# A fused encoder layer: segment 0's q by weight load, filler matmuls, 1.4 groups a pair late on, and four x tiles turned by DMA

## The chip, the cores and the metric

One Trainium2 chip, all 8 of its cores, one program on each. Each core computes 2048 of the 16384 tokens and reads 128 more tokens on either side; the cores do not talk to each other. The time is the device time of the slowest core in microseconds. Three runs of the kernel before gave 314.85, 314.3 and 313.61 us: median 314.3 us.

## The reference

One layer of a hybrid encoder, with x of 16384 x 1024 in float32:

```python
h = rmsnorm(x, pre_norm_g)
q, k, v, g_a, u_p, g_p = split(h @ w_in)          # widths 512 128 128 512 512 512
a = banded_attention(q, k, v, rel_bias, sink) * silu(g_a)      # 8 heads of 64, 2 kv heads, |i-j| <= 128
p = multiscale_pool(u_p, pool_w, pool_scale) * silu(g_p)       # windows 2 4 8 16, then 128x128 maps
x = x + rmsnorm(concat(a, p) @ w_out, post_norm_g)
```

The attention works in blocks of 128 queries, each against its own 128 keys and 128 on either side, with a bias from a bucket table and a sink logit per head. Multiplying by the gains of the first norm is folded into w_in when it is converted to bf16.

## The kernel before, in words

A core has 18 x tiles of 128 tokens (16 of its own and one on either side), cut into 4 segments of 512 tokens. One list, ORDER, holds tokens such as `("q", s, c)`; every engine's program walks through this same list and issues its own part of each token, so an engine never changes the order of its instructions. Semaphores order the engines against one another.

An x tile e goes through these tokens. `xq`: sum of squares (L775 on ScalarE; tiles 1, 3 and 5 at L850 on VectorE). `xr`: the reciprocal root, two small instructions on GpSimd (L976, L978). `xs`: scaling to bf16 into one of two buffers xb (L857 on VectorE for tiles 0 to 9, L995 on GpSimd for 10 to 17). `xt`: eight 128x128 transposes on TensorE into a PSUM bank (L640) and one copy by VectorE into hT (L864), a ring of 12 tiles. Buffer xb is free for tile e+2 when TensorE has turned tile e.

`cast` tokens convert w_in, in 18 jobs of 512 KB in the order kv (jobs 0 and 1), q (2 to 5), u, ga, gp; half of a job is done by ScalarE (L787), half by GpSimd (L972). SyncE issues the loads (L541, L550) in the order of use through 6 slots and 10 early buffers. The bias table B is made of 512-wide rows: TensorE, a copy on ScalarE (L779, after the sum of squares of tile 0), a DMA to a scratch in HBM, and two DMAs back in a skewed view (L600, L601), issued after `xs` of tile 3.

`k`, `v`, `q`, `u`, `ga`, `gp` are groups of 8 matmuls over the model dimension into one of 5 PSUM banks (L650, L659, L671). A group of q waits until all of q's weights are cast. `qk` is a pair of heads of one query block: 64 pairs in all. For a pair TensorE makes two score tiles (L695), VectorE adds the bias and takes the maximum (L898), ScalarE takes the exponential (L828), the result is turned (`pt` on TensorE at L705 for the first 12 pairs and the last 4, otherwise `dt`, a transposing DMA of 128x768 at L584 on SyncE's queue), and four pairs later `pv` multiplies by v (L718). After a block come `on` (L921) and `ot` (L726, L928). `wa` and `yt` are the pooling sums (GpSimd L1046 to L1057, VectorE L885), `post` and `pp` its map. `oh` is half of the output product of a token tile (L751, 8 matmuls), followed by its norm (L834, L982, L984), `of` (L947), the residual `rs` (L1079) and the store.

Around the 64 pairs the planner `make_order` deals out the groups: per pair `work` grows by WORK = 1.6, and each group placed takes 1. At this rate the last groups ahead of tile 12's output product are placed with the 56th pair; tile 12's two `oh` follow with the 58th, tile 13's with the 62nd, and tiles 14 and 15 come behind the last pair. x tiles 14 to 17 are turned with pairs 35 to 39.

Of the kernel before, what the change touches and what calls it, by code (L numbers as in the profile page):

```python
# [10 lines left out]
ALU = mybir.AluOpType  # L11
# [3 lines left out]
D = 1024  # L15
# [15 lines left out]
RING_HT = 12  # L31

# [35 lines left out]
def make_order():  # L68
# [36 lines left out]
    x_next, x_scale, x_turn = 10, [], []  # L105
# [57 lines left out]
    for i, pair in enumerate(pairs):  # L163
# [26 lines left out]
        work += WORK  # L190
# [101 lines left out]
for tok_ in ORDER:  # L292
    _n += {"xt": 1, "k": 1, "v": 1, "q": 1, "ga": 1, "gp": 1, "u": 1, "uh": 1, "qk": 2, "pt": 1, "pv": 1, "ot": 1, "post": 1, "oh": 1}.get(tok_[0], 0)
    GROUP[tok_] = _n
# [27 lines left out]
for tok_ in ORDER:  # L322
    if tok_[0] == "oi" or tok_[0] in ("k", "v", "q", "u", "uh", "ga", "gp", "post", "oh", "xt", "ot", "pt") and ("oi",) + tok_[1:] not in PLACE:
        if tok_[0] == "oi":
            tok_ = ("oh",) + tok_[1:]
# [86 lines left out]
dve_zero dve_sq dve_xb dve_hT dve_gate dve_uh dve_sc dve_pT dve_res dve_rden dve_on dve_cat dve_yT dve_post dve_out dve_rc  # L412
pool_ident pool_small pool_tab pool_edge pool_rc pool_poolw pool_mneg pool_bias pool_cast pool_wout pool_xb pool_uc pool_win
pool_e8 pool_ey pool_res pool_r0 pool_rstd pool_r2 pool_rstd2""".split() + [f"ld{i}" for i in range(NSLOT)] + [f"lw{i}" for i in range(EARLY)] + [f"sp_pT{i}" for i in range(NPT)] + ["oh0", "oh1"]


def build_nc():
# [69 lines left out]
    sqd = P[:].rearrange("p a b -> p (a b)")[:, 0:1024]  # L487
# [47 lines left out]
    def sp_program():  # L535
# [23 lines left out]

        def store(t):  # L560
# [17 lines left out]
        for tok in ORDER:  # L578
            if tok[0] == "dt":
# [4 lines left out]
                sp.dma_start_transpose(out=PT[:, (n - 1) % NPT, :, :], in_=P[:, (n - 1) % 3, 32:800]).then_inc(sig[TURNED[n][0]], 16)  # L584
            if tok[0] == "st":
# [6 lines left out]
            elif tok in LOAD_NO and tok[0] != "rs":  # L592
# [5 lines left out]
                if tok == ("xs", B_AT):  # L598
                    sp.wait_ge(sig["scr"], 16)
                    sp.dma_start(out=B[:, 0:4, 0:384], in_=bass.AP(tab_scr.tensor, 0, [[1, 128], [512, 4], [1, 384]])).then_inc(sig["hank0"], 16)  # L600
                    sp.dma_start(out=B[:, 4:8, 1:385], in_=bass.AP(tab_scr.tensor, 4 * 512, [[1, 128], [512, 4], [1, 384]])).then_inc(sig["hank1"], 16)  # L601
                if tok == ("xs", U_AT):
# [11 lines left out]
    def pe_program():  # L614
# [530 lines left out]
```

## Time and profile before

| | us |
|---|---|
| median of three runs | 314.3 |
| the profiled execution | 312.23 |
| its span, core 0 (the slowest) | 311.0 |
| spans of the other cores | 306.7 to 309.0 |
| TensorE busy on core 0 | 265.2 |
| VectorE, ScalarE, GpSimd busy | 183.5, 174.2, 147.9 |

The span runs from a core's first to its last instruction. The profiled execution took 1.2 us more than its span. A busy share says nothing of what bounds a stretch; the clock granted to TensorE changes how long its instructions take.

### The profile page before, as it was taken

Reading aid. Unit: us, or ns where it says so; the run is one execution under the profiler, and the core shown is the slowest. Engines: PE = TensorE matmul, PEld = TensorE weight load, DVE = VectorE, ACT = ScalarE, POOL = GpSimd, SP = SyncE. Lnnn points to the kernel's source line nnn. Section 1 sums busy time; section 2 is a strip of 40 time slices with the busy share of each in tenths; the row PEclk is TensorE's granted clock in tenths of the full one; section 3 lists DMA queues with packets and bytes.
Section 4 is the critical chain, followed back from the end, with each engine's and each line's share of the span. In section 5 each row is a group of like instructions: output and inputs, shape, how many; then the busy total and the mean of one; then the engine's idle time right before and its main releaser. Section 6 shows DMA issues by size and latency. Waiting matters only on the chain.

```text
span 311.0 us, 7391 instructions; the slowest of 8 cores (306.7 to 311.0 us)
## 1 busy us (share of the span) xinstructions
PE 265.2 (85%) x1970; PEld 137.7 (44%) x1970; DVE 183.5 (59%) x456; ACT 174.2 (56%) x447; POOL 147.9 (48%) x202
## 2 busy tenths in 40 slices
PE   0447899998868999799999989999999897959780
PEld 0225354554434444345675556545444342324330
DVE  0462055326947786777455758865758685573553
ACT  1423265776754658665676676766666573553320
POOL 1362128225762488855254588331378431550322
PEclk9999599999999999999999999999999999887687
DMA  5999999144473669799956259878272947271013
GB/s 158 330 296 329 245 306 291 56 131 141 139 209 132 172 160 191 199 178 288 224 104 171 61 140 275 228 122 187 53 188 51 213 106 133 82 158 67 0 67 135
DMA packets 55050, 52.22 MB, mean 168 GB/s; under 512 B 40506, under 2 KB 43068, under 8 KB 55012
## 3 DMA queue, kind: packets, MB, share of 16 engines
q1 hardware_dynamic: 54176, 51.65, 64.1%
q8 instruction: 17, 0.28, 0.4%
q10 hardware_dynamic: 836, 0.12, 0.3%
q14 instruction: 21, 0.17, 0.2%
HBM read 33.92 MB, written 8.40 MB: 136 GB/s over the span
## 4 chain that ended last, share of the span: by engine, by line
PE 76%; DVE 7%; issue 6%; POOL 4%; DMA 2%; ACT 2%; ACTq 0%; DVEq 0%; POOLq 0%
PE ring L671 34%; PE ring L751 18%; PE sS L695 6%; PE ob L718 5%; PE ring L650 3%; PE ring L659 3%; DMA sb_upT<-onehot 2%; PE ring L640 2%; PE ring L705 2%; DVE sb_os L947 2%; PE ring L726 1%; DVE sb_onorm L921 1%; ACT sb_Win_b L787 1%; POOL sb_rstd L978 1%; PE ring L736 1%
## 5 line engine op out<-in xcount | busy, mean ns | idle before, releaser
L671 PE MATMUL ring<-sb_hT,sb_Win_b 128*128 128x512 bf16 (+4 forms) x640 | 123.2, 342 | 8.4 <-ACT sb_Win_b L787 6.5
L898 DVE CUSTOM_DVE_ANT_0 sb_sc<-sS,sb_B 128x385 f32<-128x385 f32 x128 | 66.7, 555 | 60.5 <-PE sS L695 48.1
L828 ACT ACTIVATE sb_P<-sb_sc,sb_nm 128x385 bf16<-128x385 f32 x128 | 77.8, 609 | 43.0 <-DVE sb_nm L898 41.8
L671 PEld LDWEIGHTS ring<-sb_hT,sb_Win_b 128*128 128x128 bf16 x640 | 56.3, 99 | 57.6 <-issue 13.9
L751 PE MATMUL ring<-sb_Wout_b,sb_G 128*128 128x512 bf16 x256 | 65.1, 401 | 7.0 <-DVE sb_os L947 4.5
L1079 POOL TENSOR_TENSOR sb_os<-sb_os,sb_slots 128x1024 f32<-128x1024 f32 (+1 forms) x16 | 35.5, 2221 | 19.2 <-DVE sb_os L947 19.2
L751 PEld LDWEIGHTS ring<-sb_Wout_b,sb_G 128*128 128x128 bf16 x256 | 24.5, 102 | 34.8 <-issue 13.1
L834 ACT ACTIVATE sb_junk<-ring 128x512 bf16<-128x512 f32 x32 | 18.9, 592 | 29.7 <-PE ring L751 29.7
L1046 POOL TENSOR_TENSOR sb_ta<-sb_upT 128x527 f32<-128x527 f32 x16 | 17.5, 1092 | 26.8 <-DVE sb_yT L885 9.3
L982 POOL TENSOR_SCALAR sb_r<-sb_ms 128x1 f32<-128x1 f32 x16 | 4.8, 302 | 48.3 <-ACT sb_junk L834 47.7
L947 DVE SCALAR_TENSOR_TENSOR sb_os<-ring,sb_rstd,sb_gpost 128x512 f32<-128x512 f32 x32 | 22.5, 745 | 7.5 <-POOL sb_rstd L984 7.5
L695 PE MATMUL sS<-sb_kT,sb_qT 64*128 64x384 bf16 x128 | 25.4, 338 | 1.6 <-DVE sb_nm L898 1.4
L718 PE MATMUL ob<-sb_v,sb_PT 128*128 128x64 bf16 x384 | 22.8, 198 | 3.9 <-DVE sb_onorm L921 3.6
L807 ACT ACTIVATE sb_tt<-ring 128x512 f32<-128x512 f32 x32 | 18.8, 590 | 11.1 <-PE ring L671 11.0
L864 DVE COPY sb_hT<-ring 128x1024 bf16<-128x1024 bf16 x18 | 12.4, 687 | 20.2 <-PE ring L640 20.2
L828 ACT ACTIVATION_READ_ACCUMULATOR sb_P<-sb_sc,sb_nm 128x1 f32 x128 | 23.9, 187 | 0.0
L718 PEld LDWEIGHTS ob<-sb_v,sb_PT 128*128 128x128 bf16 x384 | 15.7, 100 | 15.6 <-issue 15.4
L874 DVE SCALAR_TENSOR_TENSOR sb_G<-sb_tt,ring 128x512 bf16<-128x512 f32 x32 | 21.6, 682 | 0.0
L976 POOL TENSOR_SCALAR sb_r<-sb_ms 128x1 f32<-128x1 f32 x18 | 4.6, 254 | 33.8 <-ACT sb_junk L775 24.2
L640 PE MATMUL ring<-sb_ident,sb_xb 128*128 128x128 bf16 x144 | 12.6, 238 | 6.6 <-DVE sb_xb L857 5.7
L801 ACT ACTIVATE sb_qT<-ring 128x512 bf16<-128x512 f32 x16 | 9.5, 596 | 14.7 <-PE ring L671 14.6
L695 PEld LDWEIGHTS sS<-sb_kT,sb_qT 64*128 64x128 bf16 x128 | 7.1, 93 | 22.6 <-issue 20.2
(84 smaller groups left out, 312.0 us busy)
## 6 DMA issues: line engine op xcount, KB each, us to landing
sb_slots<-x_ext SPq DMA_DIRECT2D x34, 512.0 KB, 5.0
y<-sb_os SPq DMA_DIRECT2D x14, 512.0 KB, 5.3
sb_slots<-w_in SPq DMA_DIRECT2D x8, 512.0 KB, 11.6
sb_slots<-w_out SPq DMA_DIRECT2D x8, 512.0 KB, 4.5
sb_Wout_b<-w_in SPq DMA_DIRECT2D x4, 512.0 KB, 14.6
sb_G<-w_in SPq DMA_DIRECT2D x4, 512.0 KB, 15.0
sb_B<-tab_scr SPq DMA_DIRECT2D x2, 768.0 KB, 19.2
sb_os<-w_in SPq DMA_DIRECT2D x2, 512.0 KB, 11.9
```

The costliest lines, as they stand in the source:

```text
L640: m = pe.transpose(out=bank_b(tok)[:, dk, :], in_=xb[:, e % 2, dk * 128:(dk + 1) * 128], identity=ident[:])
L671: m = pe.matmul(bank(tok)[:, off:off + m_], lhsT=Win_b[:, dk, wcol:wcol + 128], rhs=hT[:, dk, col:col + m_], start=(dk == 0), stop=(dk == 7))
L695: m = pe.matmul(sS[:, g, 1 - g:385 - g], lhsT=qT[s % 2][64 * g:64 * g + 64, c, (b % 4) * 128:(b % 4 + 1) * 128], rhs=kT[64 * g:64 * g + 64 ...
L718: m = pe.matmul(ob[:, h * 64:(h + 1) * 64], lhsT=PT[:, (n - 1) % NPT, 3 * g + j, :], rhs=v[:, b + j, 64 * g:64 * g + 64], start=(j == 0), ...
L751: m = pe.matmul(bank(tok), lhsT=lhs, rhs=Wout_b[:, ek, half * 512:(half + 1) * 512], start=(ek == 0), stop=(ek == 7))
L807: act.activation(out=tt[:, (n - 1) % 2, :], in_=bank(tok), func=AF.Tanh, scale=0.5).then_inc(sig["act_tanh"], 1)
L828: act.activation(out=P[:, (n - 1) % 3, 31 + 385 * g:416 + 385 * g], in_=sc[:, g, :], func=AF.Exp, bias=nm[:, g:g + 1], scale=-1.0, accum_o ...
L834: act.activation(out=junk[:, 0:512], in_=bank(tok), func=AF.Square, scale=1.0 / 32.0, accum_out=ms2[:, t, half:half + 1]).then_inc(sig["ac ...
L874: dve.scalar_tensor_tensor(out=G[s % 2][:, c + (4 if which == "gp" else 0), :], in0=tt[:, (n - 1) % 2, :], scalar=1.0, in1=bank(tok[1:]), ...
L898: dve.tensor_tensor_reduce(out=sc[:, g, :], in0=sS[:, g, 0:385], in1=B[:, 4 * g + c, ::-1], scale=-1.0, scalar=3e38, op0=ALU.add, op1=ALU. ...
L947: dve.scalar_tensor_tensor(out=os_[:, t % 2, cols], in0=bank(("oh", t, half)), scalar=rstd2[:, t:t + 1], in1=gpost[:, cols], op0=ALU.mult, ...
L1079: pool.tensor_tensor(out=os_[:, t % 2, 0:n], in0=os_[:, t % 2, 0:n], in1=slot(tok)[:, 0:n], op=ALU.add).then_inc(sig["pool_res"], 1)
```

## The change

The edits, in the order in which they act:

- All sums of squares are made by ScalarE, VectorE's are gone. Three small DMAs that ScalarE issued first (L763 to L765) move behind the sum of squares of tile 3, and the copy for the bias table moves behind that of tile 1.
- `warm` tokens: TensorE multiplies the identity by itself, 8 times ahead of each of x tiles 0, 1 and 2's transposes, 10 times ahead of tile 3's, 20 times after it. Nothing is read of the result.
- `k` of the first keys waits for its two cast jobs one after the other.
- q of segment 0 is made by `qj` tokens: token j does the matmuls of w_in's job 2+j (two of the eight steps) for all four column groups, in four banks, so it waits for one job alone. The list interleaves these with the casts, and comes to the first pair before `("q", 1, 0)` and the turning of tile 9. A pair's scores wait for their own column of q.
- The bias table comes back in two halves, the first ahead of x tile 9's load; the first two pairs wait for the first half only.
- From the 37th pair on (i = 36) `work` grows by 1.4 a pair.
- x tiles 14 to 17 are turned by a transposing DMA from xb to hT, issued by SyncE, and not by TensorE and VectorE. xb then becomes free when that DMA has landed, and the scaling of tiles 16 and 17 (GpSimd) waits for it.

```diff
     tile(0)
+    put(("warm", 8, 0), ("xt", 0))
     tile(1)
-    put(("xt", 0))
+    put(("warm", 8, 1), ("xt", 1))
     tile(2)
-    put(("xt", 1), ("xq", 3), ("xr", 3))
+    put(("warm", 8, 2), ("xt", 2))
+    tile(3)
+    put(("warm", 10, 3), ("xt", 3), ("warm", 20, 4))
+    cast(2)
+    put(("xq", 4), ("xr", 4), ("k", 0), ("xs", 4))
     cast(1)
-    put(("xs", 3), ("xt", 2))
+    put(("v", 0), ("xt", 4))
     cast(1)
-    put(("xt", 3), ("xq", 4), ("xr", 4), ("k", 0), ("xs", 4), ("v", 0), ("xt", 4))
-    cast(4)
-    put(("q", 0, 0))
+    put(("qj", 0), ("qj", 1))
+    cast(2)
+    put(("qj", 2))
     tile(5)
...
+    put(("qj", 3), ("xq", 6), ("xr", 6), ("q", 0, 0), ("xt", 5), ("xs", 6), ("q", 0, 1), ("xq", 7), ("xr", 7), ("q", 0, 2), ("q", 0, 3))
+    put(("k", 1), ("xt", 6), ("xs", 7), ("xq", 8), ("xr", 8), ("bias",), ("xt", 7), ("xs", 8), ("v", 1), ("xq", 9), ("xr", 9), ("xt", 8))
...
-        work += WORK
+        work += WORK if i < SLOW else WORK2
...
+SLOW = 36
+WORK2 = 1.4
+XT_PE = 14
...
# SyncE
+            if tok[0] == "xt" and tok[1] >= XT_PE:
+                e = tok[1]
+                sp.wait_ge(sig[XB[e][0]], XB[e][1])
+                if e >= RING_HT:
+                    sp.wait_ge(sig["pe_group"], GROUP[HT_DONE[e - RING_HT]])
+                col = e % RING_HT * 128
+                sp.dma_start_transpose(out=hT[:, :, col:col + 128], in_=xb[:, e % 2, :]).then_inc(sig[f"sp_hT{e % 2}"], 16)
...
-                if tok == ("xs", B_AT):
+                if tok == ("xs", 2):
                     sp.wait_ge(sig["scr"], 16)
+                    load_bias(0)
+                if tok == ("xs", 3):
+                    load_bias(1)
...
# TensorE
+            elif kind == "qj":
+                j = tok[1]
+                wait_job(2 + j)
+                if j == 0:
+                    pe.wait_ge(sig["dve_hT"], 5)
+                    for c in range(4):
+                        wait_bank(("q", 0, c))
+                for c in range(4):
+                    for dk in (2 * j, 2 * j + 1):
+                        m = pe.matmul(bank(("q", 0, c)), lhsT=Win_b[:, dk, c * 128:(c + 1) * 128], rhs=hT[:, dk, 128:640], start=(dk == 0), stop=(dk == 7))
+                    if j == 3:
+                        m.then_inc(sig["pe_group"], 1)
...
+            elif kind == "warm":
+                for _ in range(tok[1]):
+                    pe.matmul(ob[:, 0:128], lhsT=ident[:], rhs=ident[:], start=True, stop=True)
...
+                if b % 4 == 0:
+                    pe.wait_ge(sig["act_q"], 4 * s + c + 1)
                 if c == 0:
-                    pe.wait_ge(sig["act_q"], 4 * (s + 1))
...
# GpSimd, scaling of tiles 10 to 17
-                pool.wait_ge(sig["pe_group"], GROUP["xt", e - 2])
+                if e - 2 < XT_PE:
+                    pool.wait_ge(sig["pe_group"], GROUP["xt", e - 2])
+                else:
+                    pool.wait_ge(sig[f"sp_hT{e % 2}"], 16 * ((e - XT_PE) // 2))
```

## Rows read from the trace of the kernel before

**Rows 1.** Span and clock of two cores, and the page's clock in 40 slices.

```profile
core 0: 311.0 us, clock 0.956
core 1: 306.7 us, clock 0.964
...
PEclk9999599999999999999999999999999999887687
```

**Rows 2.** Windows of core 0: length, busy per engine, granted clock, DMA share, GB/s.

```profile
120.00:160.00 40.00, 37.73 (x324) 21.73 (x323) 26.43 (x68) 26.21 (x73) 23.11 (x26) 1.00 0.92 212
260.00:280.00 20.00, 13.95 (x86) 6.04 (x84) 13.26 (x36) 9.77 (x30) 8.82 (x8) 0.84 0.45 107
280.00:311.00 31.00, 20.95 (x126) 10.07 (x125) 13.98 (x30) 8.05 (x24) 7.47 (x9) 0.78 0.18 68
```

**Rows 3.** Timeline, 9 to 32 us: start, busy, engine, line, shape, idle before it.

```profile
9.37 1.86 PE L617 MATMUL ring<-sb_upT,sb_relb 32*8 32x512 f32 x2 [9.37 <-DMA sb_upT<-onehot]
11.27 1.01 PE L640 MATMUL ring<-sb_ident,sb_xb 128*128 128x128 bf16 x8
22.02 3.57 PE L650 MATMUL ring<-sb_hT,sb_Win_b 128*128 128x512 bf16 x8 [1.05 <-DVE sb_hT L864]
25.39 3.13 PE L659 MATMUL ring<-sb_Win_b,sb_hT 128*128 128x128 bf16 x32
26.12 0.69 POOL L972 TENSOR_SCALAR sb_Win_b<-sb_Wout_b,sb_gpre 128x512 bf16<-128x512 f32 x1 [0.55 <-DMA sb_Wout_b<-w_in]
29.09 2.56 ACT L787 ACTIVATE sb_Win_b<-sb_Wout_b,sb_gpre 128x512 bf16<-128x512 f32 x4
```

**Rows 4.** Timeline, 32 to 50 us, the same columns.

```profile
32.13 6.54 PE L671 MATMUL ring<-sb_hT,sb_Win_b 128*128 128x512 bf16 x16 [3.18 <-ACT sb_Win_b L787]
38.96 1.89 PE L671 MATMUL ring<-sb_hT,sb_Win_b 128*128 128x512 bf16 x8
40.83 0.61 PE L640 MATMUL ring<-sb_ident,sb_xb 128*128 128x128 bf16 x8
43.15 0.61 PE L640 MATMUL ring<-sb_ident,sb_xb 128*128 128x128 bf16 x8
49.39 0.33 PE L695 MATMUL sS<-sb_kT,sb_qT 64*128 64x384 bf16 x1
```

**Rows 5.** Windows of 2 us, columns as in rows 2.

```profile
30.00:32.00 2.00, 0.00 (x0) 0.00 (x0) 0.90 (x2) 1.64 (x3) 0.80 (x2) 0.81 1.07 318
32.00:34.00 2.00, 1.86 (x5) 0.74 (x6) 0.75 (x1) 0.00 (x0) 0.00 (x0) 0.50 1.03 252
38.00:40.00 2.00, 2.00 (x16) 1.15 (x15) 0.78 (x2) 1.23 (x2) 0.55 (x1) 0.98 1.00 322
```

**Rows 6.** DMA issues of the page: count, KB each, median us to landing.

```profile
sb_B<-tab_scr SPq DMA_DIRECT2D x2, 768.0 KB, 19.2
```

**Rows 7.** Groups by line, the turning of x tiles: busy, mean ns, idle before.

```profile
L864 DVE COPY sb_hT<-ring 128x1024 bf16<-128x1024 bf16 x18 | 12.4, 687 | 20.2 <-PE ring L640 20.2
L640 PE MATMUL ring<-sb_ident,sb_xb 128*128 128x128 bf16 x144 | 12.6, 238 | 6.6 <-DVE sb_xb L857 5.7 <-POOL sb_xb L995 0.9
```

**Rows 8.** The transposing DMAs of line 584: durations of issue in ns; then landing.

```profile
L584 SPq DMA_TRANSPOSE sb_PT<-sb_P x48: 1210/1212/2395, 102.5 to 276.2; - x48
...
DMA to landing us min/median/max: 2.5/3.8/7.6
```

**Rows 9.** Timeline, 183 to 195 us: x tiles 14 to 16 and the pooling chain.

```profile
183.47 0.61 PE L640 MATMUL ring<-sb_ident,sb_xb 128*128 128x128 bf16 x8 [0.87 <-POOL sb_xb L995]
...
190.08 1.12 POOL L995 TENSOR_SCALAR sb_xb<-sb_slots,sb_rstd 128x1024 bf16<-128x1024 f32 x1
...
194.28 1.03 DVE L885 SCALAR_TENSOR_TENSOR sb_yT<-sb_tb,sb_upT 128x512 bf16<-128x512 f32 x1
```

**Rows 10.** Timeline, 262 to 274 us.

```profile
262.62 2.88 PE L751 MATMUL ring<-sb_Wout_b,sb_G 128*128 128x512 bf16 x8 [1.99 <-DVE sb_os L947]
273.11 0.32 PE L695 MATMUL sS<-sb_kT,sb_qT 64*128 64x384 bf16 x1 [0.58 <-DVE sb_nm L898]
```

More of the change, by code:

```diff
@@ L292 @@
 for tok_ in ORDER:
-    _n += {"xt": 1, "k": 1, "v": 1, "q": 1, "ga": 1, "gp": 1, "u": 1, "uh": 1, "qk": 2, "pt": 1, "pv": 1, "ot": 1, "post": 1, "oh": 1}.get(tok_[0], 0)
+    if tok_[0] == "qj":
+        if tok_[1] == 3:
+            for c_ in range(4):
+                GROUP["q", 0, c_] = _n + c_ + 1
+            _n += 4
+        continue
+    if tok_ in GROUP:
+        continue
+    _n += {"xt": int(tok_[0] == "xt" and tok_[1] < XT_PE), "k": 1, "v": 1, "q": 1, "ga": 1, "gp": 1, "u": 1, "uh": 1, "qk": 2, "pt": 1, "pv": 1, "ot": 1, "post": 1, "oh": 1}.get(tok_[0], 0)
     GROUP[tok_] = _n
@@ L321 @@
 _held = {0: (-1, ("act_tab", 1)), 1: (-5, None), 2: (-4, None), 3: (-3, None), 4: (-2, None)}
[L322 to L325, printed above, removed]
+for at_ in ORDER:
+    if at_[0] == "oi":
+        takes_ = [("oh",) + at_[1:]]
+    elif at_ == ("qj", 0):
+        takes_ = [("q", 0, c_) for c_ in range(4)]
+    elif at_[:2] == ("q", 0) or at_[0] == "oh" and ("oi",) + at_[1:] in PLACE:
+        takes_ = []
+    else:
+        takes_ = [at_] if at_[0] == "xt" and at_[1] < XT_PE or at_[0] in ("k", "v", "q", "u", "uh", "ga", "gp", "post", "oh", "ot", "pt") else []
+    for tok_ in takes_:
         b_ = min(_held, key=lambda b: _held[b][0])
-        assert _held[b_][0] < PLACE[tok_], tok_
+        assert _held[b_][0] < PLACE[at_], tok_
         BANK[tok_], BANK_FREE[tok_] = b_, _held[b_][1]
@@ L631, in wait_w_in, with wait_tiles @@
                     cast_seen[name] = n
+        def wait_tiles(n):
+            pe.wait_ge(sig["dve_hT"], min(n, XT_PE))
+            for j in range(2):
+                m = len([e for e in range(XT_PE, n) if e % 2 == j])
+                if m:
+                    pe.wait_ge(sig[f"sp_hT{j}"], 16 * m)
         for tok in ORDER:
             kind = tok[0]
-            if kind == "xt":
+            if kind == "xt" and tok[1] < XT_PE:
                 e = tok[1]
@@ L844, in dve_program @@
             kind = tok[0]
-            if kind == "xq" and XQ_BY[tok[1]] == "dve":
-                e = tok[1]
-                landed(dve, ("xs", e))
-                if XQ[e][1] > 1:
-                    dve.wait_ge(sig["dve_sq"], XQ[e][1] - 1)
-                dve.tensor_tensor_reduce(out=sqd, in0=slot(("xs", e)), in1=slot(("xs", e)), scale=1.0 / D, scalar=0.0,
-                                         op0=ALU.mult, op1=ALU.add, accum_out=ms[:, e:e + 1]).then_inc(sig["dve_sq"], 1)
-            elif kind == "xs" and XS_BY[tok[1]] == "dve":
+            if kind == "xs" and XS_BY[tok[1]] == "dve":
                 e = tok[1]
```

58 lines of the change are left out of this document (27 added, 31 removed).

## The prediction, made before the changed kernel was run

> **What bounds the kernel now.** I read the cores first. Core 0 has the longest span, 311.0 us, the others at least 306.7, and the mean clock differs by less than 0.01 [rows 1], so what is said of core 0 holds roughly for all, with 2 to 4 us of its own at the end. The clock line of the page shows two places below full speed, one slice near 31 to 39 us and the last six slices.
>
> Then the windows. Between them TensorE is the bound: 37.73 of 40 us busy from 120 to 160 us, with VectorE and ScalarE at two thirds [rows 2]. What is saved ahead of that stretch is kept, as the groups behind follow TensorE. In the last 51 us it is not the bound: 13.95 of 20 us at clock 0.84, then 20.95 of 31 at 0.78.
>
> Then the timeline of the start. k of the first keys begins at 22.02. Its 8 matmuls last 3.57 us, where 8 such last 1.89 at 38.96, and v's 32 last 3.13 [rows 3, 4]. The clock is thus at the lower level there (1.2 GHz), although the window's number does not yet say so. The same is told by the transposes: 8 last 1.01 us at 11.27 and 0.61 at 40.83. Then TensorE waits 3.18 us for ScalarE, which makes its four casts of q's weights in a row from 29.09, while GpSimd's last such cast, the one that waited for its load, ran at 26.12. After that gap the clock is 0.50 until just after 38, and two groups of q take 6.54 us [rows 3 to 5]. The first scores come at 49.39.
>
> **The start, step by step.** Squares: ScalarE takes all of them; about 1.25 us each with the read-out. VectorE's copies no longer queue behind its own squares. The filler matmuls add 54 x 128 columns: a transposed 128-wide tile takes at most 1.01/8 us at the low clock, so 8 take about 1 us, and the 20 about 2.5 us at worst, 1.2 at full clock. They stand where TensorE waits anyway: between 11.27 and 22.02 the trace has 10.7 us and only four times 1 us of transposes in them. So k begins between 19.5 (the squares of tile 3 no longer behind VectorE, the casts of kv right behind) and 22.5 (the 20 filler matmuls at the low clock end late); I take 21. The three small DMAs that ScalarE now issues after tile 3's squares sit ahead of the kv casts and are in this.
>
> From there at full clock: k 1.9, v 1.8, tile 4's transposes, copy and semaphore 0.6 + 0.7 + 0.2, so q begins at 26.2. The last q weights are cast by about 27 on both engines (GpSimd 26.12 + 0.69 [rows 3]; ScalarE no longer has four in a row), and the step that needs them is third of four. So q is four times 8 matmuls without a gap, 4 x 1.75 = 7.0, and ends at 33.2. Then tiles 5 to 8 must be turned: in the trace the transposes of successive tiles stand 2.32 us apart (40.83, 43.15 [rows 4]), which is transposes, copy and scaling in a ring; k and v of the next keys, 0.9 each, fit in between. Tile 8 is done at 33.2 + 3 x 2.32 + 0.6 = 40.8, and the first scores follow: 8.6 us ahead of 49.39. Two pieces are then not yet done that were: one q group (1.89) and tile 9's turning (0.61). Net 6.1 us.
>
> Bounds of this term: nothing gained beyond the clock of k and v (3.57 - 1.89 + 3.13 - 1.8 = 3.0 us) if the tiles come late, and 8.0 if k starts at 19.5. I take -6.0. The DMA engines are full here (share 1.0 and more [rows 5]) and the changed order moves no fewer bytes. The bias table took 19.2 us to land [rows 6], about 40 us; half of it, put ahead of tile 9, should land near 36 to 37, ahead of the first scores at 40.8, and tile 9 is not needed until the second pair. If this cover is gone the first pair waits for the table, 2 us at most.
>
> **x tiles 14 to 17 by DMA.** Removed: 4 times 8 transposes at full clock, which in a busy stretch occupy TensorE for about 0.45 us (their 0.61 overlaps the next instruction), 1.8 us; one wait of 0.87 for GpSimd's scaling; and 4 copies of 0.69 on VectorE, which is not the bound [rows 7, 9]. Added: four DMA issues on SyncE. A transposing DMA of 128x768 takes 1.21 us to issue and 3.8 to land, at worst 7.6 [rows 8]; 1024 wide by the same rate 1.6 and 5, at worst 10. Behind each issue on SyncE stand the next pair's transposing DMA and loads; the pair is read four pairs later, some 14 us, which hides 1.6. GpSimd's scaling of tile 16 at 190.08 now needs tile 14's DMA landed, which SyncE issues only after tile 15's scaling (near 187), so it lands near 192: 2 us of waiting in GpSimd's order, and again for tile 17. Behind it stands the last pooling sum, and VectorE's yt at 194.28 [rows 9], behind which stand the next scores. Against 2.7 us saved there are up to 4 us of delay on GpSimd, of which most falls in its own idle time (23.11 of 40 busy [rows 2]). Bounds -2.7 and +4; I take 0, as both are near each other.
>
> **The pace of 1.4.** From the 37th pair on groups come in the pattern 1, 1, 2, 1, 2 and not 1, 2, 1, 2, 2. The 32 groups that were placed from the 37th to the 56th pair (20 pairs x 1.6) become 28; four are carried into pairs 57 to 61, which before held only tile 12's two. Those pairs are where TensorE stands idle: 6.05 us in 260 to 280, and the clock at 0.84 costs another 0.16 x 20 x 2 at most, 3 in busy time. A group at 262.62 takes 2.88 us after an idle 1.99; the pairs without groups follow each other at some 1.5 us (273.11 is one of three such [rows 10]). Upstream the four groups save 4 x 1.8 = 7.2. Downstream each stands in a pair whose own work (2 scores and 6 products, 0.7 us) plus one group is 2.5, against 1.5 without: 4 x 1.0 = 4.0 if nothing of the idle time is used. Gain 3.2 from this alone, and up to 3 more where the clock no longer falls. Bounds: 0, if the waits at the end of `of` and `on` merely move with the groups, and -8, if all idle time and clock are won. I take -5.0. What lies behind the last pair, about 20 us to the last store, stays.
>
> **Sum.** -6.0 + 0 - 5.0 = -11.0 on the profiled execution's 312.2 us (span 311.0 and 1.2 around it): 301.2. The median of the runs shown is 2.1 above that execution, so 303.3.
>
> **The clock, weighed against a rule.** The transposes of x tiles show no clock of their own in the rows except by their length. The Trainium skill (TensorE: Matmul & The Clock Gate, Part 4: PE-mode transpose) says that transposes do not count as activity for the clock. By that rule the stretch in which tiles 5 to 8 are turned holds little that counts, and the filler ahead of tile 3 counts only by itself. No row here decides it; the sum goes without it, and what would happen is the first rival.
>
> **Rivals.**
> (a) The clock is low where I want it high: either it has not risen at k, or it falls again while tiles 5 to 8 are turned, as TensorE is busy there about 4 of 7.6 us. For: an idle 3.18 us brought it down at 31 us, and an idle of 1.99 stands ahead of the slow group at 262.62. Against: gaps of 1 us did not. Price: two groups at 3.57 instead of 1.89, +3.4 us: 306.7. Chance 0.17.
> (b) The slower pace gives nothing, because the last pairs wait for one another through VectorE's `on` and `of`, not for want of groups: 308.3. For: the releaser of the 1.99 is VectorE. Against: pairs without a group are quick. Chance 0.14.
> (c) Slower. SyncE's queue is the place: four wider transposing DMAs among the pairs' own. If each lands in 10 us, GpSimd waits 7 to 8 for tile 16 and as much for 17, the pooling sum and VectorE's scores stand behind, and TensorE with them; +15 against -11 gives 318. It decides from about 5.5 us of exposed wait per tile. For: the longest landing, 7.6. Against: the median, 3.8. Chance 0.05.
> (d) The start does not do as it says, loads being the bound: the table or the weights of u land no earlier, and the 6 us are given back before 60 us. With no tail gain either this is 312 to 314. Against: after 54 us the DMA engines are no longer full and TensorE is. Chance 0.04.
> (e) Both gains at their ends, -15: 299. Chance 0.08.
> The forecast itself, 300.5 to 306: 0.52.
>
> **How the numbers follow.** The likeliest is 303.3. Range 298.5 to 309.5: it holds (a), (b) and most of (e), and leaves out (c), (d) and a little at the lower end, some 0.15. A change of 0.5% (1.6 us) is what a measurement can tell from none. Faster: forecast, (a), (b), (e), 0.91; same: 0.04 from (d); slower: 0.05 from (c).
>
> **What would show it.** k of the first keys starting near 21 and lasting 1.9; q's 32 matmuls in 7.0 us without a gap; the first scores near 41; no slice of low clock before 100 us. No wait above 1 us of GpSimd for tile 14's or 15's DMA that TensorE shares. The window between the 57th pair and the 62nd with TensorE above 90% and clock near 1. The prediction is wrong if the first scores come after 45, or if the stretch from there to the last pair has not become shorter by some 5 us.

## The result and the profile after

The changed kernel takes 317.63 us (317.15 to 317.97, four runs) against 314.3: the ratio is 1.0106, interval 1.0081 to 1.0131. It is 1.1% slower. Forecast was 303.3, range 298.5 to 309.5. A few executions of any of these kernels run slower, with the cores of one die at a lower clock; they are left out of every ratio and its interval, while a median holds all executions. The profiled execution took 317.88 us; its spans by core are 312.0 to 316.8.

The page of the slowest core (6): the span, TensorE's busy tenths and granted clock in 40 slices of 7.9 us, and the costliest group (busy, mean ns, idle before it and what ended that).

```profile
span 316.8 us, 7436 instructions; the slowest of 8 cores (312.0 to 316.8 us)
...
PE   0588869999689998999999995089899998979580
...
PEclk9999999999999999999999999569999999997787
...
L723 PE MATMUL ring<-sb_hT,sb_Win_b 128*128 128x512 bf16 (+4 forms) x594 | 112.0, 336 | 17.6 <-DMA sb_hT<-sb_xb 11.6
```

Against [rows 1] the low clock near 31 to 39 us is gone, and a hole has come near 200 us: one slice with TensorE at 0 tenths, and the clock at 5 in it and 6 behind it. The waits of the same core (total, times, longest) name it:

```profile
PE ring L723 <- DMA sb_hT<-sb_xb: 11.6, 1, 11.6
...
POOL sb_xb L1048 <- DMA sb_hT<-sb_xb: 7.2, 2, 5.2
```

TensorE waits once, 11.6 us, for a transposing DMA of an x tile; GpSimd's scaling waits 7.2 us for two others. Below are SyncE's queue from 185 us on (start, length, line), then what GpSimd and TensorE did.

```profile
185.46 1.23 SPq L614 DMA_TRANSPOSE sb_hT<-sb_xb  x1
...
193.58 0.33 SPq L575 DMA_DIRECT2D sb_slots<-x_ext  x1
194.10 1.23 SPq L614 DMA_TRANSPOSE sb_hT<-sb_xb  x1
...
200.01 0.33 SPq L575 DMA_DIRECT2D sb_slots<-x_ext  x1
200.49 1.29 SPq L614 DMA_TRANSPOSE sb_hT<-sb_xb  x1
...
203.65 2.49 SPq L614 DMA_TRANSPOSE sb_hT<-sb_xb  x1
...
192.38 1.12 POOL L1048 TENSOR_SCALAR sb_xb<-sb_slots,sb_rstd 128x1024 bf16<-128x1024 f32 x1 [5.22 <-DMA sb_hT<-sb_xb]
...
198.81 1.12 POOL L1048 TENSOR_SCALAR sb_xb<-sb_slots,sb_rstd 128x1024 bf16<-128x1024 f32 x1 [1.96 <-DMA sb_hT<-sb_xb]
...
206.89 3.57 PE L723 MATMUL ring<-sb_hT,sb_Win_b 128*128 128x512 bf16 x8 [11.55 <-DMA sb_hT<-sb_xb]
```

Read it as one serial chain. Tile 14's DMA is issued at 185.46. GpSimd scales tile 16 when that DMA has landed (192.38 to 193.50). SyncE then refills the slot that the scaling has freed (193.58), and only behind that refill, in its own order, issues tile 15's DMA (194.10), though tile 15 had long been scaled. Its landing lets GpSimd scale tile 17 (198.81 to 199.93); the refill for that stands at 200.01, and tile 16's DMA, scaled since 193.50, behind it at 200.49. Tile 17's follows at 203.65. (Tile 14's own DMA stands behind a refill in the same way, the one at 184.97 that tile 15's scaling freed.) Segment 3's first group of q needs tile 16 and begins at 206.89, at the low clock (3.57 us, as in [rows 3]). A landing takes what its row says:

```profile
L614 SPq DMA_TRANSPOSE sb_hT<-sb_xb x4: 1231/1262/2494, 185.5 to 203.7; - x4
...
DMA to landing us min/median/max: 4.5/5.3/6.8
```

The forecast was 1.6 to issue and 5 to land: the landing was right and the issue a little shorter, but what stands behind what was not looked at.

The start, TensorE of core 6, against [rows 3, 4]:

```profile
21.83 2.03 PE L727 MATMUL ob<-sb_ident 128*128 128x128 bf16 x20
23.91 1.67 PE L690 MATMUL ring<-sb_hT,sb_Win_b 128*128 128x512 bf16 x7
25.42 1.95 PE L699 MATMUL ring<-sb_Win_b,sb_hT 128*128 128x128 bf16 x32
...
29.19 7.07 PE L711 MATMUL ring<-sb_hT,sb_Win_b 128*128 128x512 bf16 x31 [1.37 <-DVE sb_hT L914]
36.09 0.61 PE L679 MATMUL ring<-sb_ident,sb_xb 128*128 128x128 bf16 x8
...
40.94 0.61 PE L679 MATMUL ring<-sb_ident,sb_xb 128*128 128x128 bf16 x8 [1.71 <-DVE sb_xb L907]
...
43.26 0.61 PE L679 MATMUL ring<-sb_ident,sb_xb 128*128 128x128 bf16 x8 [0.82 <-DVE sb_xb L907]
43.80 0.33 PE L751 MATMUL sS<-sb_kT,sb_qT 64*128 64x384 bf16 x1
```

q's 32 matmuls run without a gap in 7.07 us at full clock, but begin at 29.19, held by tile 4's copy. The first scores come at 43.80. The eight cores differ here: k begins at 20.73 (core 7) to 23.91 (core 6), the first scores come at 41.26 to 43.93, where in the kernel before they came at 45.41 to 49.39.

### The profile page after: what moved, and what is told of

Same layout as the page of the kernel before. It is cut to its first block, busy times and chain, and to the rows that moved or that the text cites. A ratio compares the mean times of both kernels' runs of the same rounds, so it can differ in the third digit from the quotient of the medians.

```text
span 316.8 us, 7436 instructions; the slowest of 8 cores (312.0 to 316.8 us)
## 1 busy us (share of the span) xinstructions
PE 259.1 (82%) x1959; PEld 138.4 (44%) x1992; DVE 177.6 (56%) x446; ACT 177.0 (56%) x453; POOL 149.8 (47%) x202
## 4 chain that ended last, share of the span: by engine, by line
PE 65%; issue 10%; DMA 8%; DVE 7%; POOL 5%; ACT 3%; DVEq 0%; ACTq 0%; SPq 0%; POOLq 0%
PE ring L723 26%; PE ring L807 15%; DMA sb_hT<-sb_xb 5%; PE sS L751 5%; PE ob L774 4%; PE ring L679 3%; DMA sb_upT<-onehot 3%; PE ring L690 2%; PE ring L699 2%; PE ring L711 2%; PE ring L761 2%; ACT sb_P L885 1%; POOL sb_xb L1048 1%; DVE sb_os L997 1%; DVE sb_xb L907 1%
## 5 line engine op out<-in xcount | busy, mean ns | idle before, releaser
L723 PE MATMUL ring<-sb_hT,sb_Win_b 128*128 128x512 bf16 (+4 forms) x594 | 112.0, 336 | 17.6 <-DMA sb_hT<-sb_xb 11.6
L723 PEld LDWEIGHTS ring<-sb_hT,sb_Win_b 128*128 128x128 bf16 x608 | 53.1, 98 | 61.2 <-issue 19.4
L807 PE MATMUL ring<-sb_Wout_b,sb_G 128*128 128x512 bf16 x242 | 61.9, 398 | 6.4 <-DVE sb_os L997 3.0
L1132 POOL TENSOR_TENSOR sb_os<-sb_os,sb_slots 128x1024 f32<-128x1024 f32 (+1 forms) x16 | 35.5, 2221 | 26.9 <-DVE sb_os L997 26.9
L807 PEld LDWEIGHTS ring<-sb_Wout_b,sb_G 128*128 128x128 bf16 x256 | 24.1, 101 | 31.6 <-issue 10.3
L1099 POOL TENSOR_TENSOR sb_ta<-sb_upT 128x527 f32<-128x527 f32 x16 | 17.9, 1117 | 26.8 <-ACT sb_upT L872 12.4
L774 PE MATMUL ob<-sb_v,sb_PT 128*128 128x64 bf16 x384 | 22.3, 195 | 7.2 <-DVE sb_onorm L971 6.2
L997 DVE SCALAR_TENSOR_TENSOR sb_os<-ring,sb_rstd,sb_gpost 128x512 f32<-128x512 f32 x32 | 22.5, 745 | 7.6 <-POOL sb_rstd L1034 7.6
L751 PE MATMUL sS<-sb_kT,sb_qT 64*128 64x384 bf16 x128 | 24.6, 335 | 0.1
L914 DVE COPY sb_hT<-ring 128x1024 bf16<-128x1024 bf16 x14 | 9.7, 690 | 22.8 <-PE ring L679 22.8
L828 ACT ACTIVATE sb_junk<-sb_slots 128x1024 bf16<-128x1024 f32 x18 | 19.0, 1053 | 2.1 <-DMA sb_slots<-x_ext 1.0
L1026 POOL TENSOR_SCALAR sb_r<-sb_ms 128x1 f32<-128x1 f32 x18 | 4.7, 262 | 29.2 <-ACT sb_junk L828 28.8
```

Source lines behind the costliest of these rows:

```text
L723: m = pe.matmul(bank(tok)[:, off:off + m_], lhsT=Win_b[:, dk, wcol:wcol + 128], rhs=hT[:, dk, col:col + m_], start=(dk == 0), stop=(dk == 7))
L751: m = pe.matmul(sS[:, g, 1 - g:385 - g], lhsT=qT[s % 2][64 * g:64 * g + 64, c, (b % 4) * 128:(b % 4 + 1) * 128], rhs=kT[64 * g:64 * g + 64 ...
L774: m = pe.matmul(ob[:, h * 64:(h + 1) * 64], lhsT=PT[:, (n - 1) % NPT, 3 * g + j, :], rhs=v[:, b + j, 64 * g:64 * g + 64], start=(j == 0), ...
L807: m = pe.matmul(bank(tok), lhsT=lhs, rhs=Wout_b[:, ek, half * 512:(half + 1) * 512], start=(ek == 0), stop=(ek == 7))
L828: act.activation(out=junk[:], in_=slot(("xs", e)), func=AF.Square, scale=1.0 / 32.0, accum_out=ms[:, e:e + 1]).then_inc(sig["act_sq"], 1)
L997: dve.scalar_tensor_tensor(out=os_[:, t % 2, cols], in0=bank(("oh", t, half)), scalar=rstd2[:, t:t + 1], in1=gpost[:, cols], op0=ALU.mult, ...
```

## The experiments

All ratios are to the kernel before on the same chip. "Pair n begins" is where VectorE's bias step of the nth pair starts, on core 3 unless another core is named.

| | kernel | median us | ratio (95%) |
|---|---|---|---|
| 1 | changed, x tiles 14 to 17 turned by TensorE | 310.25 | 0.9883 (0.9840 to 0.9926) |
| 2 | before, only their DMAs added | 314.76 | 0.9999 (0.9962 to 1.0035) |
| 3 | before, only the pace of 1.4 | 307.36 | 0.9799 (0.9758 to 0.9839) |
| 4 | only the new start | 312.45 | 0.9953 (0.9920 to 0.9986) |
| 5 | changed, DMA issued ahead of the refill | 314.16 | 0.9996 (0.9957 to 1.0036) |
| 6 | 2 with the tiles later | 330.46 | 1.0537 (1.0485 to 1.0589) |
| 7 | 3 with filler matmuls | 304.27 | 0.9699 (0.9652 to 0.9745) |
| 8 | 1 without filler | 308.54 | 0.9848 (0.9802 to 0.9894) |
| 9 | 5 with the tiles five pairs earlier | 308.44 | 0.9803 (0.9760 to 0.9846) |
| 10 | 7 with the DMAs | 310.15 | 0.9855 (0.9822 to 0.9888) |
| 11 | 8 with 0.5 group more carried once | 302.31 | 0.9602 (0.9567 to 0.9638) |
| 12 | 11 with the filler | 301.87 | 0.9596 (0.9557 to 0.9635) |
| 13 | changed, with 0.5 group more carried once | 309.99 | 0.9836 (0.9788 to 0.9883) |
| 14 | 13 with the edits of 9: DMAs early and ahead of the refill | 303.25 | 0.9628 (0.9585 to 0.9672) |

**First round: each part alone (1 to 4).**

```diff
-XT_PE = 14
+XT_PE = 18        # 1: no tile by DMA; 2: the DMA code and XT_PE = 14 put into the kernel before
+SLOW = 36         # 3: these and WORK2 = 1.4 put into the kernel before
-WORK2 = 1.4
+WORK2 = 1.6       # 4: with XT_PE = 18
```

Number 1. 

> The changed kernel, but x tiles 14 to 17 are turned by TensorE and VectorE again (XT_PE = 18). Theory S (the four transposing DMAs are the loss): in the profile TensorE waits 11.6 us for the last of them ahead of q of segment 3, some 2 us more are lost to the low clock behind it, and 1.8 us of transposes come back, so 12 to 14 us go: 304 to 306. Rival P (the slower pace is the loss, the wait only falls where groups are missing): at most 5 us go, 312 or more.

Number 2. 

> The kernel before, with the transposing DMAs for x tiles 14 to 17 as the only edit. Theory S: the chain (tile 16's scaling waits for tile 14's DMA, SyncE holds tile 15's DMA behind tile 16's slot) stands in this order too, so it is 10 to 14 us slower than before: 324 to 328. Rival P: in the order at 1.6 groups a pair nothing waits that long, 314 to 317.

Number 3. 

> The kernel before, with 1.4 groups a pair from i = 36 as the only edit. By the prediction 309.3 (5 us faster). By what the two profiles show from the 41st pair on (82.6 against 83.6 us up to the last pair, then a longer tail) only 0 to 2 us: 312.5 to 314.5.

Number 4. 

> The changed kernel with TensorE turning all x tiles and the pace 1.6 throughout, so the new start alone. The pairs up to the 36th ran 5.2 to 7.3 us earlier than before, with one group fewer placed by then (1.9 us): theory 3.5 to 5 us faster, 309.5 to 311. By the prediction 6 us: 308.3. Rival: the gain is given back behind the last pair, 313 or more.

Without the DMAs the changed kernel is 7.4 us faster (2.2% by the ratios): they cost that. But alone on the kernel before no loss is seen in the time, as the rival said, so the whole of the chain read above does not come with the DMAs but with an order. And 310.25 is not 304 to 306: something else lost 5 us or more. The pace gave 6.7 us (307.36 against 314.07 for the kernel before on the same chip), more than the 5.0 forecast and far more than the 0 to 2 read from the profiles. The start gave 1.5, less than the 3.5 to 5 expected of it and the 6 forecast, though it began pair 5 3.6 us ahead (58.59 against 62.21, of which one group not yet done is 1.9). In number 4 pairs 44 to 50 take 24.6 us against 21.4 before; TensorE's timeline there has a place that the kernel before does not have:

```profile
235.47 1.89 PE L807 MATMUL ring<-sb_Wout_b,sb_G 128*128 128x512 bf16 x8 [3.03 <-DVE sb_os L997]
```

An output group waits 3.03 us for VectorE's output step in a stretch in which no line of the kernel was changed. What had changed there is the order of the list, 200 us behind the edit.

**What changed the order.** The planner carries `work` from pair to pair and cuts it at 1.5. The new start comes to the first pair with a group of q unplaced. By the 10th pair it has caught up in groups placed, but its `work` is then 1.0 and that of the kernel before 1.5; this half group is the lag. From there on some groups come one pair later, and x tiles follow the groups that need them. In the kernel before the tokens xs 16, xt 15, xt 16, xs 17, xt 17 stand at pairs 36, 36, 37, 38 and 39; in the changed one at 37, 37, 38, 38 and 39. Tiles 14 to 16 have moved by one pair and tile 17 has not, so xs 17 now stands ahead of xt 16 and no longer behind it. The first group of q of segment 3 comes at pair 40 in both. With the tiles on TensorE this costs nothing where it happens: pairs 36 to 41 take 19.6 us in number 1, lagged, and in number 12, not lagged. On SyncE xs 16 stands ahead of xt 15 in both lists, so tile 15's DMA waits behind a refill, that for GpSimd, and GpSimd for tile 14's DMA. Only in the changed list is there a second such link: tile 16's DMA stands behind the refill of xs 17, that waits for GpSimd, and GpSimd for tile 15's DMA.

**Is it that order (5, 6)?** Number 5 moves SyncE's issue of each tile's DMA to the token that scales it, ahead of the refill. Number 6 goes the other way: it gives the kernel before plus DMAs (number 2) the bad order, by looking 8 groups ahead for the next x tile and not 10. That also brings tiles 14 to 16 two pairs later than in number 2 and tile 17 one, so it tests the order and the lateness together.

```diff
-            if tok[0] == "xt" and tok[1] >= XT_PE:
+            if tok[0] == "xs" and tok[1] >= XT_PE:      # 5, on SyncE
-AHEAD = 10
+AHEAD = 8                                               # 6, on the kernel of 2
```

Number 5. 

> The changed kernel, with one edit: SyncE issues the transposing DMA of an x tile at that tile's scaling, ahead of the slot refill, and no longer behind the next tile's scaling and refill. All four DMAs stay, and so do their bytes. Theory Q (in the changed order SyncE holds tile 15's DMA behind tile 16's refill and tile 16's behind tile 17's, each of which waits for the landing before it): TensorE's wait ahead of q of segment 3 goes from 11 us to under 2, and the median from 317.6 to 308 to 311. Rival L (the DMAs themselves are late, by their length or by the traffic): the wait stays above 8 us, 315 or more.

Number 6. 

> The kernel before with the transposing DMAs, and the planner told to start an x tile later (AHEAD 8 for 10), so that tile 16's DMA stands behind tile 17's scaling here as well, in the old order of everything else. Theory Q: the stall that e2 did not have appears, 6 to 12 us slower than before: 320 to 326. Rival N (it is the new start or the pace that makes the DMAs dear, not this inversion): within 2 us of e2, 313 to 317.

Number 6 is slower than number 2 by 5.4% in the ratios, some 17 us and more than the 6 to 12 expected. The waits of its slowest core have:

```profile
PE ring L688 <- DMA sb_hT<-sb_xb: 17.8, 1, 17.8
```

So the same DMAs cost nothing or some 17 us by the place of a few tokens. (In number 2 pairs 36 to 41 take 21.4 to 24.8 us on the eight cores against 19.2 before. On core 3 it is 2.5 us there, 1.6 by the 64th pair and 0.2 at the last instruction; why so little reaches the end was not tested.) Number 5 leaves the tiles as late as they are and changes only what stands ahead of their DMAs: TensorE's wait for the tile is gone, so that wait is the order's. But only 3.5 of the 7.4 us go with it. The rest came back as other waits, here on its slowest core, 0, with two rows of SyncE's queue:

```profile
ACT sb_P L885 <- DMA sb_PT<-sb_P: 8.6, 3, 4.8
...
PE ring L792 <- ACT sb_qT L858: 5.7, 1, 5.7
...
196.80 1.90 SPq L614 DMA_TRANSPOSE sb_hT<-sb_xb  x1
198.79 1.18 SPq L575 DMA_DIRECT2D sb_slots<-x_ext  x1
```

A pair's own transposing DMA is issued only at 200.12, behind tile 17's DMA and its refill. ScalarE waits up to 4.8 us for the landing of such a DMA ahead of a read-out of q, and TensorE 5.7 us for ScalarE's bank. Part of this is not the x tiles': ScalarE waits 2.4 to 5.5 us for pairs' DMAs in number 1 too, which has no other transposing DMAs, 6.8 to 11.4 in number 5, and at most 1.9 in number 12, which has neither x tiles' DMAs nor lag. 308 to 311 was missed: clearing one wait in a queue with everything in it moves it.

**The DMAs begun early (9).** Number 5 with tiles 14 to 17 asked for 18 groups ahead, so scaled and turned five pairs earlier.

```diff
-            ahead = max(tiles_before(u) for u in todo[:AHEAD] if u[0] != "oh")
+            ahead = max(tiles_before(u) for u in todo[:AHEAD if x_next < XT_PE else AHEAD2] if u[0] != "oh")
+AHEAD2 = 18
```

> The changed kernel with SyncE issuing at the scaling (as e5) and x tiles 14 to 17 begun some five pairs earlier (tile 16's DMA with the 33rd pair, q of segment 3 still with the 40th). Theory Q plus T (what e5 has left is ScalarE waiting for the pairs' own transposing DMAs behind the x tiles', with q's evictions and TensorE behind it): the x tiles' DMAs now lie in a stretch without a deadline, 309 to 312, near e1. Rival: the pairs' DMAs are held up wherever the x tiles' stand, 313 to 315 as e5.

308.44: the DMAs' cost is gone (number 1, without them, took 310.25), and the result lies just below the 309 to 312 expected. That it is faster than number 1 is at the edge of the intervals (0.9803 up to 0.9846, 0.9883 down to 0.9840).

**Filler alone (7, 10) and its use in the new start (8).**

```diff
+    put(("warm", 8, 0), ("xt", 0))      # 7: 8, 8, 8, 10, 16 and 36 around the first tiles, old start, pace 1.4
-    put(("warm", 8, 0), ("xt", 0))      # 8: all five warm tokens out of number 1
+    put(("xt", 0))
```

Number 7. 

> The kernel before with the pace of 1.4 and filler matmuls alone: 8, 8, 8, 10 and 16 around the first four x tiles and 36 behind tile 4's, where TensorE waited 3.2 us for the q weights; nothing else of the new start. Theory C (two groups of q at the low clock are the cost of the old start, 3.2 us, and k and v part of 3): 3 to 4 us faster than e3, 303.5 to 304.5. Rival: TensorE is ahead of the casts and x tiles there, and what the clock gives turns into waiting: 306.5 to 308.

Number 10. 

> Kernel e7 (the kernel before with the pace of 1.4 and filler) with the transposing DMAs, in the old order, where tile 16's DMA stands ahead of tile 17's scaling. Theory: as e2 against before, the DMAs neither give nor cost: 303 to 306. Rival: with fewer groups per pair there is less time ahead of q of segment 3 and part of the stall comes back, 308 or more.

Number 8. 

> Kernel e1 (the change without its transposing DMAs) without its 54 filler matmuls. Theory C: k, v and the first of q at the low clock again, 2 to 5 us slower than e1: 312 to 315. Rival (the filler only moves the start of k later, 23.9 against 22.0): within 1 us of e1.

In the old start the filler brings 1% (0.9799 to 0.9699), as expected. In the new one nothing is seen of it; number 8 is not slower than number 1 (their intervals overlap), and the expected loss of 2 to 5 us did not come. TensorE of number 8, core 2, in a view that ends at 34 us (all 32 of q's matmuls take 7.07):

```profile
22.21 3.57 PE L690 MATMUL ring<-sb_hT,sb_Win_b 128*128 128x512 bf16 x8 [1.26 <-POOL sb_Win_b L1022]
...
29.85 4.48 PE L711 MATMUL ring<-sb_hT,sb_Win_b 128*128 128x512 bf16 x20 [1.37 <-DVE sb_hT L914]
```

k lasts 3.57 us at the low clock here and 1.89 on most cores of the changed kernel, but begins earlier: at 21.4 on the mean of the eight cores, against 22.3 in the changed kernel and 22.9 in number 1, where the filler runs until it. q waits for tile 4's copy either way and begins at 28.9, against 27.8 and 28.4. So the filler takes in time most of what it wins in clock, and the 0.5 to 1.1 us that are left are within the noise of the whole. Number 10 missed too: with the tiles in the old order the DMAs should have cost nothing, as in number 2, and they cost 1.6% (0.9699 to 0.9855), 5 us. The rival had it: with fewer groups per pair there is less work of TensorE to cover them. On core 3 the DMAs add 6.2 us to pairs 36 to 41 here (25.9 against 19.6 in number 7) and 2.5 at the pace of 1.6. Number 13 has the same list from the 11th pair and is read below.

**The lag undone (11, 12).** If the planner's lag loses the start's gain, one number restores it: with 0.5 more carried once, the list is that of number 3 from the 11th pair on.

```diff
-        work = min(work, 1.5)
+        work = min(work, 1.5) + (0.5 if i == 9 else 0)
```

Number 11 (no filler). 

> Kernel e8 (new start without filler, pace 1.4, no transposing DMAs) with 0.5 added to work once, after the 10th pair: from the 11th pair on the list is token for token that of e3. Theory F (the new start leaves the planner one group behind, and the shifted order is what costs): e3 less the 1.8 to 3 us that the new start has in hand at the 5th pair: 304 to 306, some 3 us faster than e8. Rival (the gain of the start cannot be kept, whatever the order): 307 to 309.

Number 12. 

> As e11 but with the change's 54 filler matmuls. Theory F with e1 and e8: the filler lets k run at the full clock but delays it, the x tiles set the pace: the same as e11 within 1 us, 304 to 306. Rival: as e7 against e3, the filler is worth 3 us, 301 to 303.

302.31 and 301.87: 6.2 us below number 8 and 8.4 below number 1, and number 12 is the best kernel of the study. More came than the 304 to 306 expected. The list of both is that of number 3 from the 11th pair on, so against numbers 8 and 1 the order alone was changed, by one number, and the start was kept. The intervals of the two overlap: in this start, too, the filler is not seen.

**The whole change in phase (13), and with the DMAs early (14).** The same edit on the changed kernel, DMAs kept; in 14 also the edits of number 9.

Number 13. 

> The changed kernel whole (transposing DMAs of x tiles 14 to 17, 54 identity matmuls, 1.4 groups per pair) with one number changed: the planner's carried work may stand 0.5 group higher once, after the 10th pair. From the 11th pair its list is that of the pace-alone kernel: x tile 16 is turned before x tile 17 is scaled, q of segment 3 comes at pair 40. Theory G (the change lost because its start leaves the planner one group behind, which cuts the groups otherwise and puts tile 16's DMA behind tile 17's refill on SyncE): the start in phase stands at 301.9 without the DMAs, the DMAs in this order cost 5.9 (310.15 less 304.27), so 306 to 309, and TensorE's wait for sb_hT is below 2 us. Rival H (the lag is only a part, the DMAs cost as much in any order): 302 + 10 to 12, so 312 to 315, with a wait of 8 us or more of TensorE for sb_hT.

Number 14. 

> The same, with x tiles 14 to 17 scaled and turned by DMA three to five pairs earlier, and SyncE told to begin each transposing DMA right behind the scaling and ahead of the refill of the slot. Theory: what the DMAs cost is their late landing, so begun early they cost nothing, and the 32 transposes and eviction copies that they save bring at most what they took of TensorE, so 300 to 302.5 (301.9 without the DMAs). Rival: the DMAs on SyncE delay the transposing DMAs of the score pairs and the refills whenever they run, which leaves 304 or more, with waits of ScalarE for sb_PT of 3 us or more in one place.

Two stretches on core 3 hold the case: pair 36 to pair 41, and pair 57 to pair 64. Each line gives the stretch, its length, then busy time (and instructions) of TensorE, weight loads, VectorE, ScalarE, GpSimd, the granted clock, the DMA share and GB/s. The changed kernel:

```profile
178.02:207.75 29.73, 17.80 (x137) 9.24 (x134) 12.27 (x34) 13.65 (x37) 11.82 (x16) 0.79 0.91 204
261.07:290.58 29.51, 24.39 (x165) 11.24 (x165) 18.27 (x50) 15.03 (x44) 9.35 (x11) 1.00 0.43 106
```

Number 1, the DMAs away:

```profile
178.21:197.77 19.56, 17.57 (x171) 10.70 (x168) 14.63 (x37) 13.36 (x37) 12.37 (x16) 1.00 1.06 233
250.10:279.35 29.25, 24.25 (x165) 11.11 (x163) 18.23 (x49) 14.91 (x44) 9.35 (x11) 1.00 0.41 106
```

Number 13, the lag away:

```profile
182.75:207.33 24.58, 18.86 (x142) 10.14 (x139) 16.21 (x36) 13.13 (x35) 12.05 (x15) 0.93 1.01 244
259.16:283.74 24.58, 21.92 (x160) 10.48 (x157) 17.59 (x48) 14.63 (x44) 9.37 (x11) 0.99 0.46 122
```

Number 12, both away:

```profile
179.44:199.09 19.65, 18.39 (x167) 10.79 (x164) 16.21 (x39) 12.99 (x35) 10.52 (x14) 1.00 1.02 218
250.36:274.94 24.58, 21.91 (x160) 10.49 (x157) 17.53 (x48) 14.61 (x44) 9.37 (x11) 0.98 0.57 122
```

The DMAs cost 10.2 us in the first stretch on this core with the lag and 4.9 without; they touch nothing in the second. The lag costs 4.7 to 4.9 us in the second stretch, with or without DMAs: one more group stands in it (2.3 to 2.5 us more of TensorE busy) and TensorE's waits for VectorE grow from 2.7 to 5.1 us (number 12 to number 1). The other cores say the same. Over all eight the first stretch takes 29.7 to 31.1 us in the changed kernel, 24.1 to 26.8 in number 13 and 19.6 to 19.7 in numbers 1 and 12; the second takes 29.2 to 31.2 with the lag and 24.6 without, DMAs or not. The lag has a third place, pairs 41 to 44: 8.4 to 8.6 us without it, 10.4 to 11.3 in the changed kernel and 10.2 to 15.2 in number 1. By the medians the parts are: lag 8.4 us (number 1 less 12), DMAs 8.1 (number 13 less 12) or 7.4 (the changed kernel less number 1). They were taken on different chips; by the ratios, each to the kernel before on its own chip, the lag is 2.9% and the DMAs 2.4% or 2.2%.

Number 13 came out 7.6 us below the changed kernel and at 309.99 just above the 306 to 309 of its theory; TensorE no longer waits for a tile, as the theory said. The lag is half of the 15.8 us between the changed kernel and number 12, and the DMAs have a price in the old order too. GpSimd, VectorE and TensorE of its core 3 show which:

```profile
190.95 1.12 POOL L1048 TENSOR_SCALAR sb_xb<-sb_slots,sb_rstd 128x1024 bf16<-128x1024 f32 x1 [3.18 <-DMA sb_hT<-sb_xb]
192.03 1.27 POOL L1110 TENSOR_TENSOR sb_tb<-sb_ta 128x513 f32<-128x513 f32 x1
...
193.41 2.74 DVE L935 SCALAR_TENSOR_TENSOR sb_yT<-sb_tb,sb_upT 128x512 bf16<-128x512 f32 x1 [1.97 <-POOL sb_tb L1110]
196.07 0.55 DVE L948 CUSTOM_DVE_ANT_0 sb_sc<-sS,sb_B 128x385 f32<-128x385 f32 x1
...
196.78 0.32 PE L751 MATMUL sS<-sb_kT,sb_qT 64*128 64x384 bf16 x1 [3.55 <-DVE sb_nm L948]
```

Tile 16's scaling waits 3.18 us for tile 14's DMA, the last pooling sum stands behind it, VectorE's product of it behind that, the next scores' bias behind that, and TensorE waits 3.55 us; its clock then falls (a group of 16 at 197.69 takes 3.38 us). VectorE's product takes 2.74 us where 14 of its 16 on this core take 0.68 to 1.45; GpSimd's 2.33 us residual (L1132, from 193.27) runs beside it, and one runs beside the start of the only other long product too (1.89 us at 227.46, residual from 226.44). The Trainium skill (GPSIMD Engine Reference, 1. Specifications) lists GpSimd's interface to SBUF as shared with VectorE, with contention for VectorE instructions that have two inputs in SBUF; this one has two, and the trace agrees.

Number 14 has no wait for an x tile's DMA, and its first stretch takes 18.1 us on core 3, 18.1 to 19.5 on the others. It came to 303.25, between the theory's 300 to 302.5 and the rival's 304 or more, and within the intervals it is not told apart from number 12. Early DMAs are thus free, and worth nothing: the TensorE work that they save is not seen in the time. Whether they need to be early and ahead of the refill both was not tried without the lag.

## Why the prediction was wrong

**x tiles 14 to 17 by DMA: forecast 0, bounds -2.7 and +4; measured +7.4.** This is the first step that failed. The landing time was right. The step took the order of tokens in the kernel before, where tile 16's DMA is issued ahead of tile 17's scaling, and for that order it worked out a wait on GpSimd (2 us for tile 16; 2.7 to 4.7 over the cores of number 13) and put most of it into GpSimd's idle time. What the queue does was not followed: each refill waits for a scaling, each scaling for a DMA two tiles back, and in the changed list tile 15's and tile 16's DMAs both stand behind such a refill, so the landings add up one behind the other until q of segment 3. But the term was too low in the order that it looked at as well, +5 (number 10) to +8 (number 13). The step did name the path that number 13 shows, tile 16's scaling, the pooling sum, VectorE's product, the scores; it valued it as covered by 2.7 us saved on TensorE, and that saving is not there either (number 14). It left out what TensorE's wait costs again in clock.

**The sum: kept by the stretch where TensorE is the bound.** This is the second failure, and by the medians the larger one. The prediction said that what is saved ahead of 120 us is kept, as the groups follow TensorE [rows 2], and counted one unplaced group as a debt of 1.89 us. But the half group by which the planner's count is lower behind the 10th pair shifts later ones: number 1 is 8.4 us above number 12, and on core 3 the loss stands in pairs 41 to 44 (10.8 us against 8.5) and 57 to 64 (29.3 against 24.6). On the slowest core of number 1, which sets its time, the two are 14.1 and 30.9. No step asked whether the list stays the same behind an edit at its head. Start and pace together were to bring -11.0; they bring -12.7 in number 12 (4.0% by its ratio) and -3.7 in number 1 (1.2%).

**The start: -6.0.** Without the lag it is about that by the times: number 3 to number 12 is 5.5 us, 6.4 by the ratios (the filler included). That is partly luck. The steps from k on held: q 7.07 us (7.0), tiles 7 and 8 2.32 us apart (2.32), the first scores 19.9 to 20.5 us behind k (19.8). k was to begin at 21; on five cores it began at 20.73 to 21.99, and on three beyond the bound of 22.5. The filler ran until k on all of them, and on these three it began latest, at 12.2 to 12.3 and not 10.2 to 11.7. What was wrong is the starting point: the prediction read core 0 and took its 2 to 4 us for its own "at the end", but they stand at the start. There the two groups of q behind the gap take 6.54 us on core 0 and 3.40 to 5.30 on the others, and the first pair begins at 50.17 and on the others at 46.19 to 47.74. So the first pair came 5.8 us earlier on core 0 and 3.0 to 5.1 on the others, where 8.6 was forecast, with a debt of 2.5 to be taken off. The profiled executions show no 6 us either: on the median of the cores the 64th pair begins 2.9 us earlier in number 12 than in number 3 (276.65 and 279.53), and on core 0 not at all (280.04 and 279.55). How the times come to gain more than the median core is open.

**The pace: -5.0.** Measured -6.7 alone. On core 3 pairs 41 to 57 take 51.1 us in number 3 against 60.2 before, 9.1 saved where 7.2 was forecast; pairs 57 to 64 take 24.6 against 23.4, and the rest 0.6 more, 1.8 given back where 4.0 was counted ahead of any gain in clock. With the lag the last pairs give back 4.7 to 4.9 more.

**The rivals.** (c), SyncE's queue, named the place and, at 318, the size; it had 0.05. Its mechanism was landings of 10 us each. The landings were 4.5 to 6.8 and did their harm by standing in a row, and only half of its +15 is theirs. (a), the clock: k was at full clock (8 matmuls in 1.89 us on six cores), and it did not fall while tiles 5 to 8 were turned (0.61 us at 43.26, then scores at 0.33). The rule behind it (the Trainium skill, TensorE: Matmul & The Clock Gate, Part 4: PE-mode transpose), that transposes do not count as activity, would have had it fall there; the trace does not show that, though q stands close before and k and v between. (b), a pace that gives nothing, is refuted by number 3. (d), the start's gain given back before 60 us, did not happen: pair 5 begins 3.3 to 6.2 us earlier on every core.

**What was to show it.** q without a gap and no low clock near 35: as said. First scores at 41.3 to 43.9 over the cores, between the two marks, 41 and 45. No wait above 1 us of GpSimd that TensorE shares: there are 5.2 and 2.0, and TensorE's 11.6. Pairs 57 to 62 with TensorE above 90% and clock near 1: almost, 17.02 us busy of 18.98 on core 6 at clock 1.00, though the stretch grew longer. And the sign of being wrong came: from the first pair to the 64th was to become some 5 us shorter and became 9.1 longer on core 0 (239.0 to 248.1).

## What to carry to other kernels

Where a planner writes the order from a running count, compare its list before and after an edit, token by token, to the end: an edit at the head that leaves the count half a group lower moved three x tiles and the last output groups by a pair, 150 us and more behind it, and cost more than it won. When work goes from an engine to a DMA, write down for each queue what stands behind what; a double buffer, a refill and a DMA in one in-order queue make a chain in which every landing counts in full, unless the DMA is issued ahead of the refill and several pairs early. Of a bundle of edits, run each alone and each left out: the DMAs alone on the kernel before showed no change, and would have passed as harmless.

## What the runs showed of the hardware

A transposing DMA of 128x1024 bf16 from SBUF to SBUF takes SyncE 1.23 to 1.29 us to issue in the changed kernel (once 2.49), hardly more than the 1.21 of one of 128x768 [rows 8], and lands in 4.5 to 6.8 us; the issue was expected to grow with the width. A wait is paid twice: after TensorE's idle 11.55 us its next 8 matmuls took 3.57 us and not 1.89, and on core 3 the stretch around such a wait had 0.79 of the clock granted over 29.73 us against 1.00 in number 1. Filler and transposes in turns did not bring the full clock at one time: on core 6 they run from 12.3 us on, and the first instructions of full-clock length are k's at 23.91; on core 7 8 transposes took 1.06 us at 11.01, 0.61 at 13.67 and 1.01 again at 18.45, with filler between all of them, and k had its full-clock length at 20.73.
